# State space projections, attention gate and first output projection: from two matmuls a step (one wide) to three narrow ones, with another way out of PSUM

## What was changed

`sp0`, `sp1`, `ga` and `wo` leave the list of wide tiles. Their tiles are done in three matmuls of 256 columns a step. The tiles of `sp0` are then copied out by ScalarE, those of `ga` go through ScalarE's sigmoid straight from PSUM, and those of `sp1` and `wo` are taken by one VectorE operation instead of two. A semaphore `tm_free` tells ScalarE when a gate buffer has been read.

```diff
-        for name, n in (("ga", 16), ("fi", 44), ("pg", 16)):
+        for name, n in (("fi", 44), ("pg", 16)):
...
-        SUMS = ("qkv", "dt", "sp0", "sp1", "ga", "wo", "fi", "fo", "w2", "pg")
+        SUMS = ("qkv", "dt", "fi", "fo", "w2", "pg")
+        SINGLE = ("sp1", "wo")
...
-                by_dve = name in SUMS or name[:2] == "br" and i % 4 >= 2
+                by_dve = name in SUMS + SINGLE or name[:2] == "br" and i % 4 >= 2
...
-                for i in range(0, 4):
-                    for j in range(4):
-                        split_hi(C0[ph] + j + 4 * i + 1)
+                for j in range(16):
+                    split_hi(C0[ph] + j + 1)
+                    if not h:
+                        take(C0[ph] + j, E0[ph] + j, accS[:, j, :])
...
                     split_hi(C0["ga"] + j + 1)
-                    shape(E0["ga"] + j, tm[:, j % 4, :], ACT.Sigmoid)
+                    if j >= 4:
+                        act.wait_ge(tm_free, j - 3)
+                    take(C0["ga"] + j, E0["ga"] + j, tm[:, j % 4, :], ACT.Sigmoid)
...
-                    if h == 0:
-                        add(c, e, accS[:, j, :])
-                    else:
-                        add_onto(c, e, accS[:, j, :])
+                    if h:
+                        if j == 0:
+                            dve.wait_ge(*out_of(E0["sp0"] + 16))
+                        dve.wait_ge(used, 2 * c + 2)
+                        dve.tensor_tensor(accS[:, j, :], acc_of(e), accS[:, j, :], ALU.add).then_inc(summed, 1)
...
-                dve.wait_ge(shaped, SH0["ga"] + m + 1)
+                dve.wait_ge(*out_of(E0["ga"] + m + 1))
                 o = t2[:, m % 2, :]
-                dve.tensor_tensor(o, accA[:, m, :], tm[:, m % 4, :], ALU.mult)
+                dve.tensor_tensor(o, accA[:, m, :], tm[:, m % 4, :], ALU.mult).then_inc(tm_free, 1)
...
-                add(c, e, tm[:, j % 4, :])
...
-                ins = add_scaled(c, e, x1[:, j, :], modT[:, 32 + j:33 + j])
+                dve.wait_ge(used, 2 * c + 2)
+                dve.scalar_tensor_tensor(x1[:, j, :], acc_of(e), modT[:, 32 + j:33 + j], x1[:, j, :], ALU.mult, ALU.add).then_inc(summed, 1)
```

More of the change, by code:

```diff
@@ L303, in first_and_second_block @@
         hct_mm, hct_ev = sem("hidden_turned"), sem("hidden_moved")
+        tm_free = sem("tm_free")
         p_ok, p_land, h_ok = sem("p_ok"), sem("p_land"), sem("h_ok")
         SH0, _p = {}, 0
-        for name, n in (("ga", 16), ("fi", 44), ("pg", 16)):
+        for name, n in (("fi", 44), ("pg", 16)):
             SH0[name] = _p
```

## What the kernel has to compute

```python
def mixer(h, ...):
    proj = h @ w_in
    q, k, v, z, xbc, dt_raw, g_attn, g_ssm = jnp.split(proj, ...)
    ...                       # dilated attention -> attn (256 x 512)
    ...                       # state space part -> y (256 x 4096), normed by group
    merged = jax.nn.sigmoid(g_attn) * (attn @ w_attn_proj) + jax.nn.sigmoid(g_ssm) * (y @ w_ssm_proj)
    return merged @ w_out

x = x + g1 * mixer(h, ...)
```

## Baseline

| | |
|---|---|
| median of 3 runs | 3483.07 us (3478.02 to 3485.09) |
| the profiled execution, its own time | 3478.91 us |
| its span in the profile | 3477.1 us |
| TensorE matmul busy (PE) | 3289.0 us, 95% |
| TensorE weight load busy (PEld) | 2990.4 us, 86% |
| VectorE busy (DVE) | 2331.9 us, 67% |
| ScalarE busy (ACT) | 1428.9 us, 41% |
| mean granted TensorE clock | 0.978 of full speed |

### Profiler output for the unedited kernel

How to read it: one execution, slowest core, us unless ns; L and a number is a source line. 1 busy time by engine, 2 the same in 40 slices (tenths; PEclk the granted TensorE clock), 3 DMA queues, 4 the chain that set the end, 5 groups by cost and what they waited for, 6 DMA issues and landing times.

```text
span 3477.1 us, 52896 instructions
## 1 busy us (share of the span) xinstructions
PE 3289.0 (95%) x22523; PEld 2990.4 (86%) x22523; DVE 2331.9 (67%) x2875; ACT 1428.9 (41%) x1344; POOL 9.6 (0%) x8
## 2 busy tenths in 40 slices
PE   7899999999998999799999999798999999999999
PEld 2688988989998898688888788698989999999987
DVE  1686467778767978777776555578755585555656
ACT  1333554443544343233333333254456444434333
POOL 0000000000000000100000000000000000000000
PEclk9999999999999999899999999899999999999999
DMA  8786544457443856466665555454534444455544
GB/s 361 297 306 243 190 164 161 169 207 278 170 166 139 326 208 241 160 237 224 227 235 189 176 185 190 146 176 144 210 135 145 158 163 153 147 184 204 186 168 158
DMA packets 100766, 688.86 MB, mean 198 GB/s; under 512 B 10959, under 2 KB 14095, under 8 KB 25012
## 3 DMA queue, kind: packets, MB, share of 16 engines
q1 hardware_dynamic: 93024, 655.04, 52.0%
q10 hardware_dynamic: 7508, 30.44, 2.4%
HBM read 676.96 MB, written 11.62 MB: 198 GB/s over the span
## 4 chain that ended last, share of the span: by engine, by line
PE 71%; DVE 15%; ACT 4%; DMA 3%; DVEq 3%; issue 2%; ACTq 0%; POOLq 0%; POOL 0%; SPq 0%
PE accp L455 24%; PE accp L456 13%; PE accp L460 9%; PE accp L461 9%; PE accp L462 9%; DVE wlo L1392 4%; DMA mraw_a<-wm 2%; DVE cv L1637 2%; ACT whi L964 2%; PE accp L458 1%; DVEq L1636 1%; DVE hrec L1431 1%; PE pw L501 1%; DVE dec L1655 1%; DMA raw<-w 1%
## 5 line engine op out<-in xcount | busy, mean ns | idle before, releaser
L1392 DVE TENSOR_TENSOR wlo<-raw,whi 128x2048 fp32r<-128x2048 f32 (+1 forms) x544 | 1200.9, 2210 | 479.6 <-ACT whi L964 475.9
L964 ACT ACTIVATE whi<-raw 128x2048 fp32r<-128x2048 f32 (+1 forms) x544 | 1003.3, 1847 | 670.7 <-DMA raw<-w 636.0
L460 PE MATMUL accp<-act,whi 128*128 128x256 f32 x3488 | 1011.0, 290 | 15.3 <-DVE wlo L1392 10.8
L461 PE MATMUL accp<-act,whi 128*128 128x256 f32 x3488 | 991.5, 284 | 0.0
L462 PE MATMUL accp<-act,wlo 128*128 128x256 f32 x3488 | 991.2, 284 | 0.0
L455 PE MATMUL accp<-act,whi 128*128 128x512 f32 x2355 | 845.1, 401 | 22.3 <-POOL act L429 17.4
L460 PEld LDWEIGHTS accp<-act,whi 128*128 128x128 f32 x3488 | 674.2, 193 | 23.8 <-ACT gl L974 9.7
L456 PE MATMUL accp<-act,wlo 128*128 128x256 f32 x2512 | 682.6, 282 | 0.0
L461 PEld LDWEIGHTS accp<-act,whi 128*128 128x128 f32 x3488 | 674.3, 193 | 5.7 <-issue 5.3
L462 PEld LDWEIGHTS accp<-act,wlo 128*128 128x128 f32 x3488 | 673.8, 193 | 0.0
L455 PEld LDWEIGHTS accp<-act,whi 128*128 128x128 f32 x2355 | 445.9, 189 | 126.1 <-issue 12.5
(11 more groups left out here) (440 smaller groups left out, 3595.4 us busy)
## 6 DMA issues: line engine op xcount, KB each, us to landing
raw<-w SPq DMA_DIRECT2D x480, 1024.0 KB, 4.8
mraw_a<-wm SPq DMA_DIRECT2D x52, 1024.0 KB, 7.9
raw<-w SPq DMA_DIRECT2D x64, 704.0 KB, 4.0
mraw_b<-wm SPq DMA_DIRECT2D x24, 1024.0 KB, 7.0
mraw_c<-wm SPq DMA_DIRECT2D x16, 1024.0 KB, 6.9
acb<-ac_d ACTq DMA_DIRECT2D x8, 1024.0 KB, 4.7
mraw_w<-wm SPq DMA_DIRECT2D x4, 1024.0 KB, 7.6
bw_d<-br_d ACTq DMA_DIRECT2D x4, 768.0 KB
```

The costliest lines, as they stand in the source:

```text
L460: pe.matmul(acc[:, 0:S], wh, x2[:, 0, :], start=first, stop=False)
L461: pe.matmul(acc[:, 0:S], wh, x2[:, 1, :], start=False, stop=False)
L964: act.activation(whi[:, c % 4, 0:k, :], raw[:, c % 4, 0:k, :], ACT.Copy).then_inc(hi_done, 1)
L1392: dve.tensor_tensor(wlo[:, c % 4, 0:k, :], raw[:, c % 4, 0:k, :], whi[:, c % 4, 0:k, :].bitcast(F32), ALU.subtract).then_inc(lo_done, 1)
```

## On the chip

The kernel after takes 3489.85 us (median of 16 runs, 3484.23 to 3494.92), the kernel before in the same runs 3483.17 us (16 runs, 3477.85 to 3488.02).

What follows compares the result with a forecast made beforehand. The prediction took TensorE as the bound in all four phases. Its terms, 2.5 + 1 + 2.8 + 2.1, summed to +8.4 us, some +9 with uncertain waits, giving 3492 us, range 3484 to 3499.

Steps and rivals of the forecast that it cites:

- TensorE sets the pace: All four phases: TensorE has almost no idle time and is the bound; VectorE and ScalarE run beside it.
- The prediction's way to a faster end: Both projections: VectorE paces them, 13 us come back against 14 us of matmul cost, tails 2 us shorter: 3481 us.
- the price of the extra matmul: Four phases: a step goes from 0.346 to 0.360 us, 0.22 us a tile, 14 us for 64 tiles.
- The gate: forecast +2.8 us: Attention gate: 16 tiles cost +3.5 us, the tail gives back 0.7.
- 0.7 us off for the reduction ahead of the sigmoid: Gate's tail: it loses the 0.69 us reduction before the sigmoid, -0.7 us.
- The two projections: forecast +2.5 and +1: State space projections: first +2.5 us, second, with the fullest VectorE, +1, since riding modulation work loads TensorE and VectorE.
- its discount from 3.5: First projection: not all of the matmul cost arrives, as modulation work rides there; priced at +2.5 us.
- The output projection: forecast +2.1: Output projection: slower tiles cost +3.5 us, offsets in waits and tail give back 1.4.
- the offsets as -1.4: Output projection: bank released sooner 0.5 us, slower tiles hidden in that wait 0.4, last tile's tail shorter 0.5.
- The forecast of +9 us: Whole kernel: terms sum to +8.4 us, some +9 with the waits uncertain; slower by over 0.2% had chance 0.63.

## Looking back

### Why the prediction was right, and where its terms were off

**The main cause.** The kernel after is about 6 us slower because TensorE is the bound in the four phases and the three narrow matmuls of a step cost it 0.007 us more than the two they replace. Each new matmul brings a weight load of its own, and no run parts the two. In the attention gate 256 steps take 92.16 us instead of 90.34. With the wide matmul cut in two in the four phases and everything else left as before, the kernel took 3490.72 us against 3482.78, 7.9 us more; with the same cut in all phases of wide tiles it took 3513.93, 31 us more for 4240 steps, which is 0.0073 us a step. Of this the new way out of PSUM gives back little: with it alone, and the matmuls of before, the kernel took 3481.21 us.

**Right: TensorE sets the pace, and work taken off VectorE is not worth its length.** VectorE was relieved of 32.4 us, and with the matmuls unchanged this brought 1.6 us by the medians (0 to 6 by the interval). The prediction's way to a faster end, that VectorE paces the two state space projections and has 13 us to give back there, is out.

**The step that failed in size: the price of the extra matmul, 0.014 us a step.** The prediction took a wide step as 0.346 us, from a period of 5.54 us between VectorE's multiplications in the gate, and a narrow one as 0.360. The narrow one was right. The wide one is 0.353 in the gate: on TensorE itself, 90.34 us for 256 steps. The period was too short because the first of these multiplications had waited for a transfer. VectorE's first operations of the gate before (start us, length, the idle time ahead of it and what ended that):

```profile
1247.03 0.43 DVE L1742 TENSOR_TENSOR accS<-accS,gsr 128x256 f32<-128x256 f32 x1 [1.65 <-DMA gsr<-gs_d]
...
1252.56 0.42 DVE L1742 TENSOR_TENSOR accS<-accS,gsr 128x256 f32<-128x256 f32 x1
```

The first tile had ended on TensorE at about 1245.6, so VectorE began 1.4 us late, and it made that up over the 15 intervals that were counted: its last multiplication started at 1330.11, 0.2 us ahead of the end of the last tile. At 0.0071 us the extra matmul costs 1024 steps x 0.0071 = 7.3 us, not 14.

The Trainium skill, in TensorE: Matmul & The Clock Gate, section Back-to-back issue gap, gives the gap of an isolated warm matmul as the columns over 2.4 GHz plus 2.5 ns, and says that in a stream of weight loads and matmuls both set the spacing. As an estimate from its isolated gap, one more matmul a step would cost 2.5 ns, 2.6 us for 1024 steps. In this kernel, where every matmul has its weight load, the traces and runs show 7.1 to 7.3 ns a step.

**The gate: forecast +2.8 us, measured +0.3.** More than half of the difference is that price: the stream, from the gate's first matmul to its last, grew by 1.8 us and not 3.5. The rest is the tail, from there to the first matmul of the output projection, which fell from 2.64 to 1.13 us. The prediction took 0.7 us off for the reduction ahead of the sigmoid; the tail shrank by 1.5. TensorE waits there for the product of the last tile but one, and before, VectorE's queue had the last tile's reduction in front of that product:

```profile
1330.54 0.69 DVE L1402 TENSOR_REDUCE tm<-accp 128x256 f32<-128x512 f32 x1
1331.14 0.42 DVE L1731 TENSOR_TENSOR t<-accA,tm 128x256 f32<-128x256 f32 x1
...
1332.50 0.43 DVE L1422 TENSOR_TENSOR mg<-t,mg 128x256 fp32r<-128x256 f32 x1
```

After, the product needs nothing of the last tile and starts before TensorE is through with that tile:

```profile
1336.36 0.42 DVE L1737 TENSOR_TENSOR t<-accA,tm 128x256 f32<-128x256 f32 x1
...
1337.35 0.38 ACT L976 ACTIVATE tm<-accp 128x256 f32<-128x256 f32 x1 [3.57 <-PE accp L464]
...
1337.74 0.42 DVE L1427 TENSOR_TENSOR mg<-t,mg 128x256 fp32r<-128x256 f32 x1
```

Seen from the end of the stream, that first multiplication moved from 0.80 us behind it (1331.14 - 1330.34) to 0.73 us ahead of it (1337.09 - 1336.36): 1.53 us, the whole of the tail's gain.

**The two projections: forecast +2.5 and +1, measured +2.1 and +0.5, in one execution each.** The measured price makes 1.8 us in each. The forecast of the first came near by luck: its discount from 3.5 had no sum behind it, and the price under it was twice too high. The mechanism held for the second: TensorE waited 1.0 us there for banks that VectorE had not yet emptied, and the slower step removes that wait by itself, also with both additions kept. It can be gained once, by either half of the change.

**The output projection: forecast +2.1, measured +2.0, by other terms, and so by luck.** The slower steps were taken as +3.5, twice too dear, and the offsets as -1.4. In the kernel after, the transfer of x kept VectorE waiting longer. VectorE's wait for it, before:

```profile
1342.46 0.48 DVE L1751 MEMSET ssum<- 128x512 f32 x1 [7.83 <-DMA x<-xt]
```

and after:

```profile
1348.85 0.48 DVE L1756 MEMSET ssum<- 128x512 f32 x1 [8.97 <-DMA x<-xt]
```

That is 1.1 us more. With the wide matmul cut and all else as before that wait was 7.92 us, with the new way out and the matmuls of before 7.90, with the cut in all phases of wide tiles 8.52. So neither half of the change alone lengthens it; whether both together do, or it is a matter of the single execution, stays open.

**The sum.** The forecast of +9 us, 3492, stands against +6.7 by the medians and +5.9 by the ratio. That it came so near is in part luck: the price was twice too high, 14 us for 7.3, and the prediction took 5.6 us off it for what the change gives back, where the new way out alone gave back 1.6 by the medians (0 to 6 by the interval). Only the gate's tail was worth twice what was taken off for it.

### What to carry to other kernels

Price a matmul by the distance between starts on TensorE over whole tiles, not by the period of the engine that empties the banks: that engine may start late and catch up, and a price of a few ns a step is lost in it. When TensorE is the bound, another way out of PSUM pays only in the tails and where a bank is really waited for, so count the waits first; an extra matmul is paid in every step at the high clock. A phase's length in one execution is compared only where the granted clock is the same. And look at the order of the emptying engine's queue at a phase's end: an operation that must wait for the last tile, put ahead of work on the tile before it, lengthens the tail by more than itself.

### What the runs showed that was not expected

At the low clock the two forms cost the same. Behind a wait of TensorE of 2.5 us, at the start of the output projection, matmuls run for a few steps at a granted clock of 0.50, the lower level of 1.2 GHz. The kernel before:

```profile
1333.69 0.63 PE L455 MATMUL accp<-mg,whi 128*128 128x512 f32 x1
1334.12 0.41 PE L456 MATMUL accp<-mg,wlo 128*128 128x256 f32 x1
1334.33 0.63 PE L455 MATMUL accp<-mg,whi 128*128 128x512 f32 x1
```

and the kernel after, behind its wait of 5.2 us for the first tile's bank, again at 0.50:

```profile
1356.04 0.41 PE L462 MATMUL accp<-mg,whi 128*128 128x256 f32 x1
...
1356.68 0.41 PE L462 MATMUL accp<-mg,whi 128*128 128x256 f32 x1
```

Both take 0.64 us a step, which is 768 columns at 1.2 GHz and nothing besides. At 2.4 GHz 768 columns would be 0.320 us, and the steps take 0.353 and 0.360: what a matmul costs beside its columns shows only at the high clock. The length of the wait alone does not tell which clock follows. Behind the 1.0 us that is left at the gate's end after, the granted clock is 1.00 and the steps run at 0.36 us:

```profile
1338.68 0.28 PE L462 MATMUL accp<-mg,whi 128*128 128x256 f32 x1
...
1339.04 0.28 PE L462 MATMUL accp<-mg,whi 128*128 128x256 f32 x1
```

But with the wide matmul cut and all else as before, TensorE waited 3.25 us for x, longer than the 2.48 us that were followed by the low clock before, and the steps behind it ran at a granted clock of 1.00 too:

```profile
1362.34 0.39 PE L457 MATMUL accp<-mg,whi 128*128 128x256 f32 x1 [3.25 <-DVE x L1421]
...
1362.79 0.28 PE L457 MATMUL accp<-mg,whi 128*128 128x256 f32 x1
...
1363.15 0.28 PE L457 MATMUL accp<-mg,whi 128*128 128x256 f32 x1
```

What decides it stays open here.
